# A three-stage decoder layer on eight cores: 128-row blocks turned by DMA instead of by TensorE, in the mixer and in the feed-forward stage

### What is the reference?

```python
def rms_norm(x, w):
    xf = x.astype(jnp.float32)
    y = xf * lax.rsqrt(jnp.mean(xf * xf, axis=-1, keepdims=True) + EPS)
    return (y * w.astype(jnp.float32)).astype(x.dtype)
...
        h = rms_norm(x, mix_pre_norm[l])
        z = h @ w_in[l]
        q_a, k_a, v_a, q_h, f_h, i_h, g_h = jnp.split(z, split_points, axis=-1)
        attn = sliding_window_sink_attention(
...
        rec = hgrn2_group(q_h, f_h, i_h, g_h, lower_bounds[l], hgrn_out_norm[l])
        m = jnp.concatenate([attn.astype(x.dtype), rec.astype(x.dtype)], axis=-1) @ w_out[l]
        x = x + rms_norm(m, mix_post_norm[l])
        h = rms_norm(x, ca_pre_norm[l])
        mem_n = rms_norm(mem, mem_norm[l])
        c = memory_cross_attention(h, mem_n, ca_wq[l], ca_wk[l], ca_wv[l], ca_wo[l])
        x = x + rms_norm(c, ca_post_norm[l])
        h = rms_norm(x, ffn_pre_norm[l])
        y = conv_ffn(h, ffn_w_up[l], ffn_conv_w[l], ffn_conv_b[l], ffn_w_down[l])
        x = x + rms_norm(y, ffn_post_norm[l])
```

### What was edited?

Four things are changed together.

1. In the mixer, the transpositions on PE and the ACT copies behind them go. SP issues a transposing DMA instead, from the SBUF source tile straight into the SBUF destination, each over 128x1024 bf16: `n0x` (two a pair, h0 to hT), `kx` (one a pair, kt to ktok), `mx`, `n1x`, `cx` (one each a block, into tT). In the prefix pairs 0 to 14 everything stays on PE.
2. The six slots of X become two sorts. From block 30 on, slots 0 to 2 hold x for the pre-norm (`xl`), slots 3 to 5 the residual stream; for the latter x of blocks 31 to 63 is loaded a second time (`xm`).
3. Feed-forward blocks 4 to 31 are turned by DMA (`n2x`) into h2T; `n2e` then multiplies h2T by the weights in place, now from SBUF instead of from PSUM.
4. The table ORDER is written anew for all five queues, PSUM banks included; in it `vw` and `cs` of a block stand further behind `wo`, x is loaded ahead of the first weights, and the last folding steps (`fvw`) stand at the start of the mixer.

```diff
-SHARED = {"n2q": "n0q", "n2a": "n0a", "n2b": "n0b", "n2h": "n0h", "n2t": "n0t", "mq": "n1q", "ma": "n1a",
-          "mb": "n1b", "mh": "n1h", "mmt": "n1t", "fq": "pq0", "fa": "pa0", "fb": "pb0", "fm": "pm0",
+SHARED = {"n2q": "n0q", "n2a": "n0a", "n2b": "n0b", "n2h": "n0h", "mq": "n1q", "ma": "n1a",
+          "mb": "n1b", "mh": "n1h", "mmt": "n2t", "fq": "pq0", "fa": "pa0", "fb": "pb0", "fm": "pm0",
           "fadd": "padd0"}
 
-DMAS = {"xl", "stl", "ml", "wbl", "xs", "upl", "wbfl", "dnl", "n2l", "xrl", "ost", "frl", "wc"}
+DMAS = {"xl", "stl", "ml", "wbl", "xs", "upl", "wbfl", "dnl", "n2l", "xrl", "ost", "frl", "wc", "n0x", "kx", "mx", "n1x", "cx", "xm", "n2x"}
...
-                add(ti + 9.2, "pe", "n2t", m + 4)
-                add(ti + 9.3, "dve", "n2e", m + 4)
+                add(ti + 0.5, "sp", "n2x", m + 4)
+                add(ti + 5.0, "dve", "n2e", m + 4)
...
+    def x_in(b):
+        if b < FB:
+            return b % 6
+        return b % 3
+
+    def x_mid(b):
+        return 3 + (b - FB - 1) % 3
+
+    def x_has(b):
+
+        return s_x[x_in(b)], 16 * (b // 6 + 1 if b < FB else 5 + (b - FB) // 3 + 1)
+
+    def xm_has(b):
+        return s_x[x_mid(b)], 16 * (5 + (b - FB - 1) // 3 + 1)
+
     def stored(b):
-        return 16 * sum(1 for c in range(FB + 1, b + 1) if c % NX == b % NX)
+        return s_xs[(b - FB - 1) % 3], 16 * ((b - FB - 1) // 3 + 1)
...
             elif kind in ("f", "qh", "qa"):
-                pe.wait_ge(*at("n0e", s))
+                if s < NP:
+                    pe.wait_ge(*at("n0e", s))
+                else:
+                    pe.wait_ge(*hx(2 * s))
...
             elif kind == "u":
-                pe.wait_ge(*at("kte", s))
+                pe.wait_ge(s_kx, 16 * (s - NP + 1))
                 pe.wait_ge(*at("ie", s))
...
-            elif kind in ("mt", "n1t", "ct", "n2t"):
-                if kind == "mt":
-                    src = mix[s % 2]
-                    pe.wait_ge(*at("on", s))
-                    pe.wait_ge(*at("rec", s // 2))
-                elif kind == "n1t":
-                    src = hc[s % 2]
-                    pe.wait_ge(*at("n1h", s))
-                elif kind == "ct":
-                    src = hc[s % 2]
-                    pe.wait_ge(*at("cp", s))
-                else:
-                    src = h2[s % 2]
-                    pe.wait_ge(*at("n2h", s))
+            elif kind == "n2t":
+                pe.wait_ge(*at("n2h", s))
                 ub = UB(key)
                 for k in range(8):
-                    ins = pe.transpose(ub[:, k * 128:(k + 1) * 128], src[:, k * 128:(k + 1) * 128], ident)
+                    ins = pe.transpose(ub[:, k * 128:(k + 1) * 128], h2[s % 2][:, k * 128:(k + 1) * 128], ident)
             elif kind in ("wo", "cs", "vw"):
-                pe.wait_ge(*at({"wo": "me", "cs": "n1e", "vw": "cte"}[kind], s))
+                pe.wait_ge(*bx({"wo": "mx", "cs": "n1x", "vw": "cx"}[kind], s))
...
-            elif kind in ("me", "n1e", "cte"):
-                src = {"me": "mt", "n1e": "n1t", "cte": "ct"}[kind]
-                act.wait_ge(*at(src, s))
-                if kind == "me":
-                    if s - 2 > FB:
-                        act.wait_ge(*at("vw", s - 2))
-                    if s <= FB + 2:
-                        act.wait_ge(*at("sc", 31))
-                ins = A(out=tT[s % 2].rearrange("p k t -> p (k t)"), in_=UB((src, s))[:, 0:1024], func=AF.Copy)
...
                 act.wait_ge(s_xn[s % 2], 16 * ((s + 1) // 2 + 1 if s % 2 else s // 2 + 1))
                 if s <= 0:
                     act.wait_ge(*at("o", NP + NM - 1))
-                else:
+                elif s < 6:
                     act.wait_ge(*at("n2t", s - 2))
+                else:
+                    act.wait_ge(*nx(s - 2))
...
+                if s >= 4:
+                    dve.wait_ge(*nx(s))
+                else:
+                    dve.wait_ge(*at("n2t", s))
+                    ub = UB(("n2t", s))[:, 0:1024].rearrange("p (k t) -> p k t", k=8)
                 if s == -1:
                     dve.wait_ge(*at(*hT_reader[LASTP]))
                     ins = dve.tensor_tensor(hh, ub[:, :, 126:128], gain.to_broadcast([128, 8, 2]), ALU.mult)
...
+                elif s >= 4:
+                    i = s % 4
+                    ins = dve.tensor_tensor(h2T[:, :, i * 128:(i + 1) * 128], h2T[:, :, i * 128:(i + 1) * 128],
+                                            gain.to_broadcast([128, 8, 128]), ALU.mult)
...
             if kind == "xl":
-                if s >= NX:
-                    if s - NX > FB:
-                        sp.wait_ge(s_xs[s % NX], stored(s - NX))
-                    else:
-                        sp.wait_ge(*at("n0h", s - NX))
-                sp.dma_start(out=X[s % NX], in_=xall[s]).then_inc(s_x[s % NX], 16)
+                if s >= FB + 3:
+                    sp.wait_ge(*at("n0h", s - 3))
+                elif s >= 6:
+                    sp.wait_ge(*at("n0h", s - 6))
+                sp.dma_start(out=X[x_in(s)], in_=xall[s]).then_inc(x_has(s)[0], 16)
+            elif kind == "xm":
+                if s >= FB + 4:
+                    sp.wait_ge(*stored(s - 3))
+                else:
+                    sp.wait_ge(*at("n0h", s - 4))
+                sp.dma_start(out=X[x_mid(s)], in_=xall[s]).then_inc(xm_has(s)[0], 16)
+            elif kind == "n0x":
+                sp.wait_ge(*at("n0h", s))
+                sp.wait_ge(*at(*hT_reader[s // 2 - 2]))
+                i = s % 2 * 128
+                sp.dma_start_transpose(out=hT[s // 2 % 2][:, :, i:i + 128], in_=h0[s % 2]).then_inc(hx(s)[0], 16)
+            elif kind == "kx":
+                sp.wait_ge(*at("kt", s))
+                sp.wait_ge(*at("sacc" if s == NP else "u", s - 1))
+                sp.dma_start_transpose(out=ktok.rearrange("p (i k) -> p i k", k=128), in_=kt).then_inc(s_kx, 16)
+            elif kind == "mx":
+                sp.wait_ge(*at("on", s))
+                sp.wait_ge(*at("rec", s // 2))
+                if s - 2 > FB:
+                    sp.wait_ge(*at("vw", s - 2))
+                sp.dma_start_transpose(out=tT[s % 2], in_=mix[s % 2]).then_inc(bx(kind, s)[0], 16)
+            elif kind == "n1x":
+                sp.wait_ge(*at("n1h", s))
+                sp.wait_ge(*at("wo", s))
+                sp.dma_start_transpose(out=tT[s % 2], in_=hc[s % 2]).then_inc(bx(kind, s)[0], 16)
+            elif kind == "cx":
+                sp.wait_ge(*at("cp", s))
+                sp.wait_ge(*at("cs", s))
+                sp.dma_start_transpose(out=tT[s % 2], in_=hc[s % 2]).then_inc(bx(kind, s)[0], 16)
+            elif kind == "n2x":
+                sp.wait_ge(*at("n2h", s))
+                sp.wait_ge(*at("up", s // 4 - 1, NJ - 1))
+                i = s % 4 * 128
+                sp.dma_start_transpose(out=h2T[:, :, i:i + 128], in_=h2[s % 2]).then_inc(nx(s)[0], 16)
```

More of the change, by code:

```diff
@@ L233 @@
+pm0.61 ors.31 padd0.61 den.63 rcp.63 on.63 rec.31 n1h.61 n2h.-1 n2h.0 n2e.-1 n2e.0 pm1.60 padd1.60 mxx.61 n2h.1
+crc.61 cp.61 n2e.1 n2h.2 pm0.62 padd0.62 n2h.3 n2e.2 n1h.62 n2e.3 pm1.61 padd1.61 t1.0.0 t0.0.0 pm0.63 mxx.62
+padd0.63 mu.0.0 crc.62 cp.62 n1h.63 t1.0.1 t1.0.2 t0.0.1 t0.0.2 pm1.62 mxx.63 padd1.62 mu.0.1 mu.0.2 crc.63
+cp.63 t1.0.3 t0.0.3 t1.0.4 t0.0.4 mu.0.3 t1.0.5 mu.0.4 t0.0.5 pm1.63 mu.0.5 padd1.63 t1.0.6 t0.0.6 t1.0.7 mu.0.6
 t0.0.7 t1.0.8 mu.0.7 t0.0.8 t1.0.9 mu.0.8 t0.0.9 t1.0.10 mu.0.9 t0.0.10 t1.0.11 mu.0.10 t0.0.11 t1.0.12 mu.0.11
@@ L598, in build_program @@
     s_x = [sem(f"s_x{i}") for i in range(NX)]
-    s_xs = [sem(f"s_xs{i}") for i in range(NX)]
+    s_xs = [sem(f"s_xs{i}") for i in range(3)]
     s_stg = [sem(f"s_stg{i}") for i in range(4)]
@@ L604, in build_program, with nx, hx, bx @@
     s_wc = sem("s_wc")
+    s_hx = [sem(f"s_hx{i}") for i in range(4)]
+    s_bx = [sem(f"s_bx{i}") for i in range(2)]
+    s_kx = sem("s_kx")
+    s_nx = [sem(f"s_nx{i}") for i in range(2)]
+    def nx(m):
+        return s_nx[m % 2], 16 * ((m - 4) // 2 + 1)
+    def hx(b):
+        return s_hx[b % 4], 16 * ((b - FB) // 4 + 1)
+    def bx(kind, b):
+        return s_bx[b % 2], 16 * (3 * ((b - FB - 1) // 2) + ("mx", "n1x", "cx").index(kind) + 1)
     s_up = [sem(f"s_up{i}") for i in range(7)]
@@ L633, in tensor_engine @@
             if kind == "n0t":
+                pe.wait_ge(*at("n0h", 2 * s))
                 pe.wait_ge(*at("n0h", 2 * s + 1))
```

468 lines of the change are left out of this document (231 added, 237 removed), and 2 rows, old and new, of the table READER.

### What did one profiled run look like?

How to read it: one execution, slowest core, us unless ns; L and a number is a source line. 1 busy time by engine, 2 the same in 40 slices (tenths; PEclk the granted TensorE clock), 3 DMA queues, 4 the chain that set the end, 5 groups by cost and what they waited for, 6 DMA issues and landing times.

```text
span 2127.9 us, 40471 instructions; the slowest of 8 cores (2117.3 to 2127.9 us)
## 1 busy us (share of the span) xinstructions
PE 1966.2 (92%) x12852; PEld 1091.9 (51%) x12852; DVE 1475.5 (69%) x2265; ACT 1268.8 (60%) x2047; POOL 503.9 (24%) x1285
## 2 busy tenths in 40 slices
...
DMA packets 45134, 165.83 MB, mean 78 GB/s; under 512 B 4848, under 2 KB 5104, under 8 KB 44400
## 3 DMA queue, kind: packets, MB, share of 16 engines
...
## 4 chain that ended last, share of the span: by engine, by line
PE 79%; ACT 6%; issue 5%; DVE 5%; POOL 2%; DMA 2%; ACTq 0%; DVEq 0%; SPq 0%; POOLq 0%
PE ps L810 28%; PE ps L821 14%; PE ps L772 14%; PE ps L656 9%; PE ps L677 6%; PE ps L759 2%; ACT tT_sb L992 1%; PE ps L639 1%; DMA stg_sb<-wst 1%; DMA X_sb<-xall 1%; ACT L833 1%; ACT hT_sb L873 1%; POOL sm_sb L1354 1%; ACT P_sb L983 1%; POOL sm_sb L1357 1%
## 5 line engine op out<-in xcount | busy, mean ns | idle before, releaser
L810 PE MATMUL ps<-h2T_sb,upw_sb 128*128 128x512 bf16 x2816 | 617.3, 381 | 12.3 <-DVE h2T_sb L1300 11.2
L810 PEld LDWEIGHTS ps<-h2T_sb,upw_sb 128*128 128x128 bf16 x2816 | 275.0, 98 | 344.7 <-issue 30.8
L821 PE MATMUL ps<-dnw_sb,aT_sb 128*128 128x512 bf16 x1408 | 308.6, 379 | 0.0
L1354 POOL TENSOR_SCALAR sm_sb<-sm_sb 128x1 f32<-128x1 f32 x230 | 68.4, 297 | 883.8 <-ACT junk_sb L1064 303.5
L1308 DVE SCALAR_TENSOR_TENSOR cb_sb<-ps,vecs_sb,cb_sb 128x511 f32<-128x511 f32 x352 | 247.5, 745 | 41.2 <-ACT cb_sb L1044 34.4
L1044 ACT ACTIVATE cb_sb<-ps,vecs_sb 128x512 f32<-128x512 f32 x352 | 254.8, 775 | 1.3 <-issue 0.8
L1318 DVE SCALAR_TENSOR_TENSOR cb_sb<-ps,vecs_sb,cb_sb 128x510 f32<-128x510 f32 x352 | 246.3, 742 | 0.0
L821 PEld LDWEIGHTS ps<-dnw_sb,aT_sb 128*128 128x128 bf16 x1408 | 136.9, 98 | 161.1
L1051 ACT ACTIVATE uh_sb<-ps 128x4 f32<-128x4 f32 x176 | 30.6, 174 | 222.8 <-PE ps L810 216.5
L1064 ACT ACTIVATE junk_sb<-ps 128x1024 bf16<-128x1024 f32 x32 | 32.8, 1024 | 202.0 <-PE ps L821 202.0
L1357 POOL TENSOR_TENSOR sm_sb<-sm_sb 128x1 f32<-128x1 f32 x230 | 139.7, 608 | 33.2 <-POOL sm_sb L1354 7.9
...
## 6 DMA issues: line engine op xcount, KB each, us to landing
X_sb<-xall SPq DMA_DIRECT2D x64, 512.0 KB, 5.3
x2d<-X_sb SPq DMA_DIRECT2D x33, 512.0 KB, 2.9
xn_sb<-x2d SPq DMA_DIRECT2D x33, 512.0 KB, 5.9
xr_sb<-x2d SPq DMA_DIRECT2D x32, 512.0 KB, 4.4
out<-xr_sb SPq DMA_DIRECT2D x32, 512.0 KB, 2.7
stg_sb<-wst SPq DMA_DIRECT2D x24, 512.0 KB, 12.4
upb<-wup POOLq DMA_DIRECT2D x22, 512.0 KB, 5.7
upw_sb<-upb SPq DMA_DIRECT2D x22, 512.0 KB, 7.3
```

The costliest lines, as they stand in the source:

```text
L810: ins = mm(u[:, 512 * v:512 * v + 512], upw[:, j, v * 1024 + k * 128:v * 1024 + (k + 1) * 128], h2T[:, k, :], start=k == 0, stop=k == 7)
L821: ins = mm(u[:, n * 512:(n + 1) * 512], aT[:, j, i * 128:(i + 1) * 128], dnw[:, j, n * 512:(n + 1) * 512], start=j == 0, stop=j == NJ - 1)
```

### How fast was the old version?

| | |
|---|---|
| median of 3 runs | 2125.49 us (2125.41 to 2128.45) |
| profiled execution | 2129.48 us, its span 2127.9 us on core 5, the slowest (the others 2117.3 to 2125.3) |
| PE, share of the span busy | 1966.2 us, 92% |
| DVE, ACT, POOL | 1475.5 us (69%), 1268.8 us (60%), 503.9 us (24%) |
| mean granted PE clock | 0.981 of full speed on core 5 |
| DMA, mean rate | 78 GB/s |

### What was predicted before the run?

The prediction took PE to bound both mixer and feed-forward: 85 + 26 = 111 us off the profiled 2129.5 gave 2018.5, or 2014.5 from the median. It took 2018 us, range 1975 to 2100.

### Faster or slower?

New time over old: 0.9744, so faster.

The changed kernel takes 2073.41 us (median of 4 runs) against 2126.63 us of the kernel before on the same chip (2125.41 to 2128.45). The ratio is 0.9744, 95% interval 0.9725 to 0.9763: faster by 2.6%, some 54 us. Three of the four runs lie between 2070.32 and 2074.90; the fourth, 2376.64 us, had the cores of one die at a lower granted clock, and such runs are in no ratio of this text. The forecast was 2018 us, range 1975 to 2100. So the sign and the range were right, and half of the expected gain is missing: the profiled execution took 2071.92 us, 57.6 less than the 2129.48 of before, where the sum of the prediction had 111.

The account below looks back on a forecast made before the run.

Parts of the forecast that it names:

- transpositions cost it 5.0 us a pair: Mixer, PE: removing 9 groups of eight transpositions a pair takes busy time from 49.5 to about 44.5 us.
- the slower rival: Serial transposition: the eight parts of a transposing DMA follow one another, landing in 10 us; about 2265 us, chance 0.13.
- L = 3.5 us: Time of a 256 KB transposing DMA from issue to landing, taken as 3.5 us, range 2.5 to 5.3.
- SP's queue costs 2.2 us a pair: Mixer: transpositions queued behind stores and reloads make PE wait as much as the old copy waits, 2.2 us a pair.
- The bound from `cs` to `vw` (3.5 us free): Mixer, PE's order: 8.0 us of products less at least 4.5 of softmax leave 3.5 us for the transposition.
- 5.0 times 17 pairs, 85 us: Mixer: a pair falls from 53.7 to 48.7 us, 5.0 less, over 17 pairs 85 us.
- Start counted as 0: Start of the kernel and mixer: gain of 0 to 10 us and loss of 0 to 12, together counted as 0.
- Feed-forward 7 x 3.7 = 26 us: Feed-forward group ends: PE saves 3.7 us of last transposition, multiplication and transpositions between `dn`, times 7 groups, 26 us.
- up to 3 of the 8: Feed-forward: x2d loads queued behind earlier transpositions use up to 3 of 8 us to spare before the last `dn` ends.
- The second load and the slots worth nothing: Mixer: 33 extra 512 KB loads of x are covered by idle DMA engines; earlier slot freeing alone gains nothing.
- Idle time goes too: Rival, mixer: PE idles only 1.5 us a pair, so a pair takes 46.0 us; 1969 us in all, chance 0.15.
- The late queue: Rival, mixer: landing and SP's queue together take 5.5 to 6 us, tile tT sets the pair at 51.2; 2057 us, chance 0.22.

Follow-up runs that it names:

- ffn_only: The kernel before with only part 3 (blocks 4 to 31 turned by DMA), the load of block 4g+5 queued ahead of `n2x` of 4g+4: 2101.1 us.
- load_first: The changed kernel with one place number different: in SP's queue the load of block 4g+5 stands ahead of `n2x` of block 4g+4: 2047.7 us.

### Why was the prediction right in sign and half in size?

- **PE bounds both stages; transpositions cost it 5.0 us a pair.** Right. The windows give 50.4 busy and 4.3 idle for the slowest core's pair before, 46.2 and 4.3 after. The clock record of these two cores has 20.5 us of the 630 at half clock before and 44.4 after; half of that is lost, 0.9 and 1.8 us a pair. At full clock a pair is 49.5 and 44.4 busy: 5.1 less, for 5.0 forecast. The new order of PE's steps came with the removal, and no run has one without the other, so its own share in the pair is open.
- **The clock stays.** Missed: as a mean of the eight cores 24.7 us of the window are at half clock before and 37.9 after, which costs 0.4 to 0.5 us a pair more. That PE's new, longer waits for DMAs bring it is likely but was not tested. The forecast named the clock only under the slower rival.
- **L = 3.5 us.** Right for tT, 3.2 to 3.3 in the median; but `cx` of the burst above took 9.1. Of the two rules of the Trainium skill, the one of "Advanced Engine Details and Errata", section on the X-bar transpose, held roughly: a transposing DMA of 256 KB lands in 3.3 us where a plain copy of it takes 2.6. For that of "VectorE: DVE Perf Modes", section on the three transpose paths, no run here turns a single 128x128; the estimate of eight in turn, 10.5 us, is not what the trace shows.
- **SP's queue costs 2.2 us a pair.** Near in size (tT waits 1.6, ktok 0.2), though for another reason than the one given, stores and reloads ahead: with those in the same places, plain copies lose most of the waits. SP is busy 1.2 us and more with each turn, which no row of before showed, and casts in flight stretch the issue and the landing. The bound from `cs` to `vw` (3.5 us free) compared L alone with the gap. Queue, issue and landing together do not fit into it, and `vw` is where 22.2 us are waited.
- **5.0 times 17 pairs, 85 us.** This step failed by 25 us. The pair of 53.7 us was read from three pairs; the 14 steady ones take 54.7, which moves the level but not the difference. A steady pair gave 4.49 (14 x 0.51 = 7 us short, about what the clock costs); and only 14 pairs are steady. Three more were counted at full price, 15 us, though their work lies in the stretches at the edges, where the start lost 2.5 in all, the tail won 3.2, and a bank choice took 3.7: 3.0 lost instead of 15 won.
- **Start counted as 0.** Within its bounds of 10 and 12 us: 8.2 us won up to `o` of pair 15, 10.7 lost in the next two pairs.
- **Feed-forward 7 x 3.7 = 26 us.** The term was right (26.3 in ffn_only, 26.6 in load_first); the step that failed is the one that let the loads of x2d behind earlier transpositions cost "up to 3 of the 8" us of slack of n2h. It followed the late load only into its own block's chain. ACT executes in order, and behind the square that waits for the load stand the GELUs that feed the running `dn`. The loss was 26.6 us, by coincidence the whole term.
- **The second load and the slots worth nothing.** Not refuted: 0 to 5 us.
- **The rivals.** The serial transposition is excluded by L. "Idle time goes too" did not come, as idle stayed at 4.3 us. The late queue came nearest in time (2057), but the tile tT did not bind through it: PE's waits for mix to tT are 2.7 us in the window. The forecast's range was said to leave out the serial case and the far end of the second; it also left out 1969 and 2125 us, two more of the rivals' own times.
- **The signs named.** L, the 72 products a pair, waits for tT under 40 us (27 in all) and group ends without a wait for h2T came. The period of 48 to 49 us did not (50.2).
- **What is luck.** The total lies in the range because the range was wide: one term, the feed-forward's, was lost whole, and the mixer's 85 us came as 60.
